# The last two tiles of an output projection, and the norms after it, in two token parts

## The chip, the core and the metric

The kernel runs on one core of a Trainium2 chip. Its engines work side by side and meet only at semaphores: TensorE (PE) multiplies into PSUM, VectorE (DVE) and ScalarE (ACT) work element by element, GpSimd (POOL) does so in SBUF alone, and SyncE (SP) issues DMA transfers. The metric is the device time of one execution in microseconds, the median of the runs.

## The reference

One inference step of two layers over 520 tokens (512 of a prompt, 8 samples), width 1024, all in float32. Layer one is a state-space mixer: normalise x, project, scan, a gated projection (w_glu), then the output projection w_out (2048 to 1024), whose result is normalised and added to x. Layer two attends over keys and values made from that x. What lies around the change is:

```
out = y @ w_out                          # y: 520 x 2048
x   = x + rms_norm(out, norm_post)       # rms_norm(v, g) = v / sqrt(mean(v*v) + eps) * g
kv  = rms_norm(x, kv_norm) @ w_kv        # 1024 to 2048
```

## The kernel before

Activations lie transposed: features on the partitions, the 520 tokens along the free dimension. Every float32 product is three products of a high and a low part (w_hi x_hi, w_hi x_lo, w_lo x_hi). Each weight block of 8 x 128 rows by 128 columns (a unit, 512 KB) is loaded by SP into one of two buffers `raw`, copied to its high part by ScalarE (`split_hi`) and subtracted to its low part by POOL (`split_lo`). A PSUM bank ends at 512 floats, so the tokens are cut into 0:256 and 256:520 (`CUTS`), and each weight row block is multiplied by one cut and then by the other.

**The gate stage** (`glu`). After two plain tiles come 14 groups of seven half-size products (`n` counts them from 0, `p` is the place in the group), each of 24 matmuls, made with sums of weight blocks and of y halves. Per product, ScalarE copies results (`move_x`, L1702 to L1710) and makes the high part of the weights three products ahead (`weights_hi`, L1691); VectorE adds results (`move`, L1835 to L1844), sums weight blocks (`sum_weights`, L1782 to L1788), makes low parts (`sum_lo`, L1794) and stores gated y (`store_y`, L1816). One of the y sums is made by POOL (`last_sum`, L1571 to L1582) with its high part by ScalarE (`last_sum_hi`, L1675), in two chunks. Each engine runs its list in the order written. Before the loop ScalarE does the second `last_sum_hi`; VectorE stores the second tile's y after product 0. At the end TensorE waits for all 56 additions and starts tile 0 of the output projection (`early_tile`), whose rows 0 to 7 and 8 to 15 need the low parts of y that VectorE makes (`low`, L1851 and L1854).

**The output projection** (`residual` as called by `ssm_out`, L2034 to L2040). Eight tiles `m` of 128 features by 520 tokens, two units each. SP loads the remaining units as buffers come free, then x in its natural layout (eight transfers of 256 KB and one of 32 KB), then the first two units of w_kv. VectorE copies each tile out (L2007), ScalarE squares it (L300), VectorE adds the squares (`fold`, L321 and L324). After the last tile TensorE adds over the features with a matrix of ones (`add_quarters`, L311): the four quarters of the tokens go to four groups of 32 partitions. ScalarE takes the root (L349), VectorE the reciprocal (L334), and TensorE spreads the result to all partitions and tokens (`spread`, L342, eight passes). For each f of the eight tiles TensorE turns x (`transpose_x`, L1982 and L1983), VectorE scales (L2017) and adds (L2024), ScalarE squares the new x (L300) and TensorE sums the squares (L311). The root of the K/V norm follows.

**The mixer** begins in a new block: reciprocal, spread, copy to SBUF (L355), then per tile k a scaling (L370), high part (L394) and low part (L364). `first_tiles` (L186) multiplies the first two K tiles together, k by k, as they come; the plain tiles (L170) follow, with VectorE's copies (L2636) and further work between.

## Time and profile before

| | |
|---|---|
| median of 3 runs | 1376.72 us (1376.39 to 1388.45) |
| profiled execution | 1376.73 us, span 1374.6 us |
| PE busy | 1269.4 us (92% of the span) |
| DVE, ACT, POOL busy | 883.5, 546.3, 480.4 us |
| granted TensorE clock, mean over the span | 0.968 |

All times of rows count from the start of the span. A busy TensorE is not one at its peak: the granted clock of a stretch says how fast it ran, 1.00 being 2.4 GHz and 0.50 being 1.2 GHz. In a timeline, the bracket behind an instruction gives how long its engine had been idle, and what released it.

### The profile page before, as it was taken

To read this page: it belongs to the slowest core of one execution; us is meant where nothing else is said; L and a number is where in the kernel's file an instruction comes from. 1 tells how busy PE (TensorE), PEld (TensorE's weight loads), DVE (VectorE), ACT (ScalarE), POOL (GpSimd) and SP (SyncE) were. 2 spreads that over 40 slices of the span, in tenths; PEclk is the share of its full clock that TensorE was granted. 3 is DMA by queue.
4 is the path that set the end of the run, shared out by engine and by line. 5 is a ranking of instruction groups with operands and counts; after the bars stand their busy time and mean duration, and the time that the engine had idled before them with its cause. 6 is when DMAs were issued, how large, how long until landed. Compare 5 with 4: busy or idle time off the path is not lost. (4 is left out here: it accounts for less than half of the span.)

```text
span 1374.6 us, 28174 instructions
## 1 busy us (share of the span) xinstructions
PE 1269.4 (92%) x11469; PEld 1191.3 (87%) x11469; DVE 883.5 (64%) x1349; ACT 546.3 (40%) x931; POOL 480.4 (35%) x286
## 2 busy tenths in 40 slices
PE   4998879989989899999999998899999899898997
PEld 3998879989889899999999996799978788788785
DVE  5886678986758776777769014671158776666632
ACT  4233342226454244444445222332355454443531
POOL 2212210000015734423434342133366667574400
PEclk9999999999999999999999997799999999999999
DMA  9578974438735334443432333225356786675501
GB/s 203 90 127 130 148 139 116 137 131 293 267 80 155 84 92 117 139 118 92 138 116 62 93 102 83 60 81 173 101 163 216 217 265 217 214 253 166 223 23 40
DMA packets 248063, 194.58 MB, mean 142 GB/s; under 512 B 44752, under 2 KB 232040, under 8 KB 247184
## 3 DMA queue, kind: packets, MB, share of 16 engines
q1 hardware_dynamic: 247152, 159.48, 44.1%
q10 hardware_dynamic: 800, 33.53, 6.9%
q8 instruction: 80, 1.31, 0.4%
q14 instruction: 31, 0.25, 0.1%
HBM read 172.60 MB, written 53.87 MB: 165 GB/s over the span
## 5 line engine op out<-in xcount | busy, mean ns | idle before, releaser
L112 POOL TENSOR_TENSOR w_lo<-raw,w_hi 128x1024 fp32r<-128x1024 f32 x84 | 203.9, 2429 | 507.5 <-ACT w_hi L107 261.2
L170 PE MATMUL acc<-act_hi,w_hi 128*128 128x256 f32 (+1 forms) x816 | 169.2, 289 | 6.6 <-PEq L488 3.7
L170 PE MATMUL acc<-act_lo,w_hi 128*128 128x256 f32 (+1 forms) x816 | 166.7, 286 | 0.0
L170 PE MATMUL acc<-act_hi,w_lo 128*128 128x256 f32 (+1 forms) x816 | 166.2, 285 | 0.0
L107 ACT ACTIVATE w_hi<-raw 128x1024 fp32r<-128x1024 f32 x88 | 93.1, 1058 | 137.2 <-PE acc L170 96.8
L170 PEld LDWEIGHTS acc<-act_hi,w_hi 128*128 128x128 f32 x816 | 128.8, 192 | 8.8 <-issue 5.6
L170 PEld LDWEIGHTS acc<-act_lo,w_hi 128*128 128x128 f32 x816 | 128.9, 192 | 0.0
L170 PEld LDWEIGHTS acc<-act_hi,w_lo 128*128 128x128 f32 x816 | 128.7, 191 | 0.0
L2539 PE MATMUL acc<-act_hi,w_hi 128*128 128x256 f32 (+1 forms) x512 | 112.1, 301 | 11.7 <-ACTq L2859 11.2
L1595 POOL TENSOR_TENSOR w_lo<-raw,w_hi 128x1024 fp32r<-128x1024 f32 x28 | 72.6, 2599 | 116.6 <-ACT w_hi L1691 116.6
L2539 PE MATMUL acc<-act_lo,w_hi 128*128 128x256 f32 (+1 forms) x512 | 104.5, 286 | 0.0
L2539 PE MATMUL acc<-act_hi,w_lo 128*128 128x256 f32 (+1 forms) x512 | 104.0, 285 | 0.0
L2539 PEld LDWEIGHTS acc<-act_hi,w_hi 128*128 128x128 f32 x512 | 80.0, 192 | 19.0 <-ACTq L2859 14.8
L1651 PE MATMUL acc<-y_sum_hi,w_hi 128*128 128x260 f32 x296 | 85.1, 288 | 6.2 <-ACT gate_a L1702 3.5
L1651 PE MATMUL acc<-y_sum_hi,w_lo 128*128 128x260 f32 x296 | 85.1, 288 | 0.0
L1651 PE MATMUL acc<-y_sum_lo,w_hi 128*128 128x260 f32 x296 | 84.7, 286 | 0.0
L2373 POOL TENSOR_SCALAR scores<-scores,prob_scale 128x384 f32<-128x384 f32 x64 | 81.1, 1267 | 6.3
L2539 PEld LDWEIGHTS acc<-act_lo,w_hi 128*128 128x128 f32 x512 | 80.9, 192 | 0.0
L2539 PEld LDWEIGHTS acc<-act_hi,w_lo 128*128 128x128 f32 x512 | 80.7, 191 | 0.0
L2656 DVE SCALAR_TENSOR_TENSOR scores<-near_distances,neg_slopes,acc 128x256 f32<-128x256 f32 x64 | 30.2, 472 | 75.5 <-PE acc L2432 75.5
L2371 POOL TENSOR_TENSOR scores<-scores 128x128 f32<-128x128 f32 x64 | 37.6, 588 | 76.7 <-DVE prob_scale L2671 76.7
L1651 PE MATMUL acc<-act_lo,w_hi 128*128 128x260 f32 x224 | 63.5, 283 | 0.0
(405 smaller groups left out, 3354.2 us busy)
## 6 DMA issues: line engine op xcount, KB each, us to landing
raw<-a_w_glu SPq DMA_DIRECT2D x64, 512.0 KB, 5.1
s_kv<-cache_kv ACTq DMA_DIRECT2D x8, 4088.0 KB, 15.8
raw<-a_w_in SPq DMA_DIRECT2D x32, 512.0 KB, 4.3
raw<-b_w_in SPq DMA_DIRECT2D x32, 512.0 KB, 4.2
q_spread<-scratch_q SPq DMA_DIRECT2D x16, 768.0 KB, 6.9
raw<-a_w_out SPq DMA_DIRECT2D x16, 512.0 KB, 3.8
raw<-w_kv SPq DMA_DIRECT2D x16, 512.0 KB, 4.1
k_rows<-cache_kv SPq DMA_DIRECT2D x32, 256.0 KB, 5.3
```

The lines of the kernel that those rows point to most:

```text
L107: act.activation(self.wh[s][:, :, :], self.mem.raw[s][:, :, :], ACT.Copy).then_inc(self.hi_ready, 1)
L112: pool.tensor_tensor(self.wl[s][:, :, :], self.mem.raw[s][:, :, :], self.wh[s][:, :, :].bitcast(F32), ALU.subtract).then_inc(self.lo_ready, 1)
L170: ins = nc.tensor.matmul(mem.acc[a][:, 256 + lo:256 + hi], w[s][:, k, :], x[:, k0 + k, lo:hi], start=first and k == 0 and i == 0, stop=las ...
L1595: pool.tensor_tensor(wl[s][:, :, :], raw[block_at(g, RAW_OF[p])][:, :, :], wh[s][:, :, :].bitcast(F32), ALU.subtract).then_inc(w_lo, 1)
L1651: ins = nc.tensor.matmul(bank_of(g, p), a[s][:, k, :], x[:, k, :], start=first and k == 0 and i == 0, stop=k == 7 and i == 2, skip_group_c ...
L2371: pool.tensor_tensor(x[:, 2, :], x[:, 2, :], x[:, 3, :], ALU.add).then_inc(scaled, 1)
L2373: pool.tensor_scalar(x[:, 0:3, :], x[:, 0:3, :], linv[:, i:i + 1], None, ALU.mult).then_inc(scaled, 1)
L2539: ins = nc.tensor.matmul(acc[a][:, 256 + lo:256 + hi], w[t % 2][:, k, :], x[:, k, lo:hi], start=k == 0 and i == 0, stop=k == 7 and i == 2)
L2656: v.scalar_tensor_tensor(x[:, 0:2, :].rearrange("p a k -> p (a k)"), near[:, r, :], slope[:, head:head + 1], src[:, 0:256], ALU.mult, ALU. ...
```

## The change

In the gate stage three places change: ScalarE does the second `last_sum_hi` after product 0's copy and the split for product 3; VectorE stores the second tile's y after product 1 instead of 0; and TensorE starts the output projection when the 55th addition and the 52nd copy are done.

The output projection is written out without loops. Tiles 0 to 5 are as before. Tiles 6 and 7 have two further weight buffers and are formed in four half-tiles: first tokens of 6, first tokens of 7, second tokens of 7, second tokens of 6. After each of the eight row blocks k of the third and fourth half-tile TensorE does a step of `first_chain`: turning x, summing squares (three `add` calls: the folded tiles, tile 6, tile 7), spreading, and summing the squares of the new x, all for the first 256 tokens. `take_root`, `invert` and `spread` have a token part h as argument and work on 64 or 66 columns in place of 130; the spread goes to banks 2 and 3 of the four auxiliary ones. Then the second part (264 tokens) goes through the same steps. While it does, the first four tiles of the K/V norm's first part are scaled and split (`early`). The rest of them is done in the mixer in the order LATE. x is loaded behind unit 7 instead of behind unit 15. ScalarE takes a root at the start of the block, into a place that is overwritten later. The K/V norm has its own result buffer `full`, and its squares and those of the output norm are summed in different banks.

```diff
+ROOTS = (slice(0, 64), slice(64, QUARTER))
+HALVES = tuple(slice(*c) for c in CUTS)
+EARLY = 4
+LATE = ((0, 4), (1, 0), (1, 1), (1, 2), (1, 3), (1, 4), (0, 5), (1, 5), (0, 6), (1, 6), (0, 7), (1, 7))
...
+    def add(self, pe, h, x, first, last):
+        lo, hi = CUTS[h]
+        n = (hi - lo) // 4
+            ins = self.nc.tensor.matmul(self.sums[rows, ROOTS[h]], self.mem.ones[:, rows],
+                                        x[:, lo + n * c:lo + n * c + n], start=first, stop=last)
...
+    def keep(self, v, h):
+        v.wait_ge(self.rstd_spread, h + 1)
+        v.tensor_copy(self.full[:, slice(*CUTS[h])], self.spread_at[h]).then_inc(self.kept, 1)
+    def scale(self, v, gains, i, f, c):
+        if i >= 2:
+            v.wait_ge(self.act_lo, i - 1)
+        v.scalar_tensor_tensor(self.tmp[f % 2][:, c], mem.xT[:, f, c], mem.vec[:, gains + f:gains + f + 1],
+                               self.full[:, c], ALU.mult, ALU.mult).then_inc(self.scaled, 1)
+    def high(self, act, first, i, f, c):
+        act.wait_ge(self.scaled, i + 1)
+        act.activation(self.mem.acth[:, first + f, c], self.tmp[f % 2][:, c], ACT.Copy).then_inc(self.act_hi, 1)
+    def low(self, v, first, i, f, c):
+        v.wait_ge(self.act_hi, i + 1)
+        v.tensor_tensor(mem.actl[:, first + f, c], self.tmp[f % 2][:, c],
+                        mem.acth[:, first + f, c].bitcast(F32), ALU.subtract).then_inc(self.act_lo, 1)
...
-            pe.wait_ge(moved, 4 * G_N)
+            pe.wait_ge(moved, 4 * G_N - 1)
+            pe.wait_ge(x_moved, 4 * G_N - 4)
...
-            last_sum_hi(1)
             for n in range(N):
                 g, p = divmod(n, 7)
                 if p in (0, 2, 4, 6):
                     move_x(n)
                 if n + 3 < N:
                     weights_hi(n + 3)
+                if n == 0:
+                    last_sum_hi(1)
...
                 move(n)
                 if n + 3 < N:
                     prepare(n + 3)
-                if n == 0:
+                if n == 1:
                     for h in range(2):
                         store_y(1, h, gb)
...
+def ssm_out(nc, mem, ten, dram):
...
+    T6, T7 = DT - 2, DT - 1
+    slot = [n % 2 for n in range(2 * T6)] + [2, 3, 0, 1]
+    x_at = [[acc[f % 2][:, 0:256] for f in range(DT)], [acc[f % 2][:, 512:776] for f in range(DT)]]
...
+            for n in range(4, 2 * DT):
+                u = n % 2
+                dn.load(sp, n, u, w[:, 8 * u:8 * u + 8, cols(n // 2)])
+                if n == 7:
+                    xp = ten["x_prompt"][0, :, :].rearrange("(c j) d -> j c d", j=L)
+                    for j in range(L):
+                        sp.dma_start(xtok[64 * (j % 2):64 * (j % 2) + 64, j // 2, :], xp[j]).then_inc(x_in, 16)
+                    sp.dma_start(xsam[:, :], ten["x_sample"][:, 0, :]).then_inc(x_in, 16)
+            nxt.load_first(sp, dn, 2 * DT)
+            for n in range(3, 2 * DT):
+                pool.wait_ge(dn.hi_ready, n + 1)
+                pool.tensor_tensor(dn.wl[slot[n]][:, :, :], mem.raw[n % 2][:, :, :],
+                                   dn.wh[slot[n]][:, :, :].bitcast(F32), ALU.subtract).then_inc(dn.lo_ready, 1)
+            nxt.split_lo_first(pool)
+        @block.tensor
+        def _(pe):
+            def half(m, h, step=None):
+                lo, hi = CUTS[h]
+                for u in range(2):
+                    n = 2 * m + u
+                    pe.wait_ge(dn.lo_ready, n + 3)
+                    wh, wl = dn.wh[slot[n]], dn.wl[slot[n]]
+                    for k in range(8):
+                        for i, (a, x) in enumerate(((wh, xh), (wh, xl), (wl, xh))):
+                            ins = nc.tensor.matmul(acc[m % 2][:, 256 + lo:256 + hi], a[:, k, :], x[:, 8 * u + k, lo:hi],
+                                                   start=u == 0 and k == 0 and i == 0, stop=u == 1 and k == 7 and i == 2)
+                        if u == 1 and k == 7:
+                            ins.then_inc(cut_done, 1)
+                        if step:
+                            step(8 * u + k)
+            def turn_x(h, f):
+                if f >= 2:
+                    pe.wait_ge(added, DT * h + f - 1)
+                to = x_at[h][f]
+                for b in range(2):
+                    ins = nc.tensor.transpose(to[:, P * b:P * b + P], xtok[:, 2 * h + b, P * f:P * f + P], mem.ident[:, :])
+                if h:
+                    ins = nc.tensor.transpose(to[:, 256:264], xsam[:, P * f:P * f + P], mem.ident[0:NS, 0:NS])
+                ins.then_inc(x_full, 1)
+            def sum_output(h):
+                nm.add(pe, h, nm.tmp[0], True, False)
+                nm.add(pe, h, nm.sq[0], False, False)
+                nm.add(pe, h, nm.sq[1], False, True)
+            def sum_x(h, f):
+                pe.wait_ge(kv.squared, DT * h + f + 1)
+                kv.add(pe, h, kv.sq[f % 2], f == 0, f == DT - 1)
+            def first_chain(s):
+                if s == 1:
+                    pe.wait_ge(x_in, 16 * (L + 1))
+                    pe.wait_ge(moved_a, 1)
+                    turn_x(0, 0)
+                if s == 3:
+                    pe.wait_ge(moved_a, 2)
+                    turn_x(0, 1)
+                if s == 4:
+                    pe.wait_ge(folded, T6)
+                    pe.wait_ge(nm.squared, DT)
+                    sum_output(0)
+                if s == 8:
+                    nm.spread(pe, 0)
+                if s >= 12 and s % 2 == 0:
+                    f = (s - 12) // 2
+                    if f + 2 < DT:
+                        turn_x(0, f + 2)
+                    if f < DT:
+                        sum_x(0, f)
+            for m in range(1, T6):
+                dn.tile(pe, m, m % 2, m // 2, xh, xl)
+            for m in (T6, T7):
+                pe.wait_ge(dn.acc_free[m % 2], m // 2 + 1)
+                half(m, 0)
+            half(T7, 1, first_chain)
+            half(T6, 1, lambda s: first_chain(16 + s))
+            kv.spread(pe, 0)
+            pe.wait_ge(nm.squared, DT + 2)
+            sum_output(1)
+            pe.wait_ge(moved_b, 2)
+            for f in range(2):
+                turn_x(1, f)
+            nm.spread(pe, 1)
+            for f in range(DT):
+                if f + 2 < DT:
+                    turn_x(1, f + 2)
+                sum_x(1, f)
+            def square(m):
+                act.wait_ge(dn.acc_free[m % 2], m // 2 + 2)
+                if m >= 2:
+                    act.wait_ge(folded, max(m - 1, 1))
+                act.activation(nm.sq[m % 2][:, :], ot[:, m, :], ACT.Square).then_inc(nm.squared, 1)
+            def high(n):
+                act.wait_ge(dn.landed[n % 2], 16 * (n // 2 + 1))
+                if n < 2 * T6:
+                    act.wait_ge(dn.unit_read, n + 1)
+                elif slot[n] < 2:
+                    act.wait_ge(dn.unit_read, n - 1)
+                act.activation(dn.wh[slot[n]][:, :, :], mem.raw[n % 2][:, :, :], ACT.Copy).then_inc(dn.hi_ready, 1)
+            def square_x(h, f):
+                act.wait_ge(added, DT * h + f + 1)
+                if f >= 2 or h:
+                    act.wait_ge(kv.summed, DT * h + f - 1)
+                act.activation(kv.sq[f % 2][:, HALVES[h]], mem.xT[:, f, HALVES[h]], ACT.Square).then_inc(kv.squared, 1)
+            def second_cut(m, done):
+                act.wait_ge(cut_done, done)
+                x = acc[m % 2][:, 512:776]
+                act.activation(nm.sq[m % 2][:, HALVES[1]], x, ACT.Square).then_inc(nm.squared, 1)
+                act.activation(ot[:, m, HALVES[1]], x, ACT.Copy).then_inc(moved_b, 1)
+            def next_high(n):
+                act.wait_ge(nxt.landed[n], 16)
+                act.wait_ge(cut_done, 3)
+                act.activation(nxt.wh[n][:, :, :], mem.raw[n][:, :, :], ACT.Copy).then_inc(nxt.hi_ready, 1)
+            act.activation(nm.root[:, 0:1], mem.cst[:, 0:1], ACT.Sqrt)
+            for n in range(3, 2 * DT):
+                high(n)
+                if n >= 4 and n % 2 == 0 and n // 2 - 2 < T6 - 1:
+                    square(n // 2 - 2)
+            square(T6 - 1)
+            for m in (T6, T7):
+                act.wait_ge(moved_a, m - T6 + 1)
+                act.wait_ge(folded, m - 1)
+                act.activation(nm.sq[m % 2][:, HALVES[0]], ot[:, m, HALVES[0]], ACT.Square).then_inc(nm.squared, 1)
+            nm.take_root(act, 0, 3)
+            for f in range(DT):
+                square_x(0, f)
+                if f == 4:
+                    second_cut(T7, 3)
+            next_high(0)
+            kv.take_root(act, 0, DT)
+            second_cut(T6, 4)
+            next_high(1)
+            for i in range(2):
+                kv.high(act, 0, i, i, HALVES[0])
+            nm.take_root(act, 1, 6)
+            kv.high(act, 0, 2, 2, HALVES[0])
+            for f in range(DT):
+                square_x(1, f)
+            kv.high(act, 0, 3, 3, HALVES[0])
+            kv.take_root(act, 1, 2 * DT)
...
+            def add_x(h, f):
+                c = HALVES[h]
+                n = c.stop - c.start
+                scaled = nm.tmp[f % 2][:, 0:n] if h else nm.tmp[1][:, 256 * (f % 2):256 * (f % 2) + n]
+                at = DT * h + f
+                if f >= 2:
+                    v.wait_ge(added, at - 1)
+                v.scalar_tensor_tensor(scaled, ot[:, f, c], mem.vec[:, V_APOST + f:V_APOST + f + 1],
+                                       nm.spread_at[h], ALU.mult, ALU.mult).then_inc(begun, 1)
+                v.wait_ge(begun, at + 1)
+                v.wait_ge(x_full, at + 1)
+                v.tensor_tensor(mem.xT[:, f, c], x_at[h][f], scaled, ALU.add).then_inc(added, 1)
+            def early(i):
+                kv.scale(v, V_KV, i, i, HALVES[0])
+                kv.low(v, 0, i, i, HALVES[0])
...
+            for m in (T6, T7):
+                v.wait_ge(cut_done, m - T6 + 1)
+                v.tensor_copy(ot[:, m, HALVES[0]], acc[m % 2][:, 256:512]).then_inc(moved_a, 1)
+            nm.invert(v, 0)
+            v.wait_ge(nm.rstd_spread, 1)
+                add_x(0, f)
+            v.wait_ge(added, DT)
+            kv.invert(v, 0)
+            kv.keep(v, 0)
+            v.wait_ge(kv.kept, 1)
+            for i in range(2):
+                early(i)
+            nm.invert(v, 1)
+            early(2)
+            v.wait_ge(nm.rstd_spread, 2)
+            for f in range(DT):
+                add_x(1, f)
+            early(3)
...
-            dn.first_tiles(pe, *xk, lambda k: pe.wait_ge(nm.act_lo, k + 1))
+            dn.first_tiles(pe, *xk, lambda k: pe.wait_ge(nm.act_lo, EARLY + LATE.index((1, k)) + 1))
...
-            nm.invert(v)
-            nm.apply(v, V_KV, 0)
+            nm.invert(v, 1)
+            for i, (h, f) in enumerate(LATE):
+                if i == 1:
+                    nm.keep(v, 1)
+                    v.wait_ge(nm.kept, 2)
+                nm.scale(v, V_KV, EARLY + i, f, HALVES[h])
+                if i:
+                    nm.low(v, 0, EARLY + i - 1, LATE[i - 1][1], HALVES[LATE[i - 1][0]])
+            nm.low(v, 0, 2 * DT - 1, DT - 1, HALVES[1])
...
-            nm.apply_hi(act, 0)
+            for i, (h, f) in enumerate(LATE):
+                nm.high(act, 0, EARLY + i, f, HALVES[h])
```

## Rows read from the trace of the kernel before

**Rows 1.** Windows: us, each engine's busy time (instructions), granted clock, DMA.

```profile
770.00:839.80 69.80, 69.75 (x581) 69.54 (x579) 7.24 (x12) 15.37 (x17) 28.95 (x12) 1.00 0.45 120
...
839.80:864.70 24.90, 17.05 (x120) 10.91 (x120) 15.78 (x20) 9.23 (x14) 2.35 (x2) 0.59 0.00 1
...
870.50:884.00 13.50, 13.39 (x90) 13.42 (x91) 8.98 (x14) 4.77 (x7) 2.41 (x1) 0.78 0.02 4
```

**Rows 2.** Timeline of TensorE: start, duration, line, operation [idle before, releaser].

```profile
847.83 2.10 PE L342 MATMUL aux<-a_out_post_rstd,ident 128*128 128x130 f32 x8
...
851.52 1.12 PE L1982 MATMUL acc<-ident,a_out_x 128*128 128x128 f32 x4 [1.58 <-DVE xT L2024]
...
852.77 0.66 PE L311 MATMUL aux<-norm_kv_sq,ones 128*32 128x130 f32 x8
...
870.61 0.77 PE L186 MATMUL acc<-act_hi,w_hi 128*128 128x256 f32 x2 [3.08 <-DVE act_lo L364]
```

**Rows 3.** Timeline of VectorE over the same stretch.

```profile
849.97 0.76 DVE L2017 SCALAR_TENSOR_TENSOR a_out_post_tmp<-xT,vec,aux 128x520 f32<-128x520 f32 x1 [3.13 <-PE aux L342]
...
850.76 0.70 DVE L2024 TENSOR_TENSOR xT<-acc,a_out_post_tmp 128x520 f32<-128x520 f32 x1
...
864.74 0.97 DVE L334 RECIPROCAL norm_kv_rstd<-norm_kv_root 128x130 f32<-128x130 f32 x1 [1.89 <-PEq L1905]
```

**Rows 4.** Timeline of ScalarE over the same stretch.

```profile
862.88 0.64 ACT L300 ACTIVATE norm_kv_sq<-xT 128x520 f32<-128x520 f32 x1 [1.20 <-DVE xT L2024]
...
864.06 0.37 ACT L349 ACTIVATE norm_kv_root<-aux,cst 128x130 f32<-128x130 f32 x1 [0.55 <-PE aux L311]
```

**Rows 5.** Timeline of TensorE, gate stage, first matmuls of products 2, 4, 5, tile 0.

```profile
462.41 0.36 PE L1651 MATMUL acc<-y_sum_hi,w_hi 128*128 128x260 f32 x1 [3.53 <-ACT gate_a L1702]
...
472.55 0.36 PE L1651 MATMUL acc<-y_sum_hi,w_hi 128*128 128x260 f32 x1 [2.62 <-DVE w_lo L1794]
...
477.01 0.29 PE L1651 MATMUL acc<-act_hi,w_hi 128*128 128x260 f32 x1
...
745.94 0.51 PE L170 MATMUL acc<-y_hi,w_hi 128*128 128x256 f32 x2 [1.46 <-DVE gate_a L1844]
...
752.15 0.48 PE L170 MATMUL acc<-y_hi,w_hi 128*128 128x256 f32 x2 [0.19 <-DVE y_lo L1854]
```

**Rows 6.** Windows of one microsecond, TensorE: busy time, granted clock, DMA.

```profile
464.00:465.00 1.00, 1.00 (x6) 0.50 0.00 0
...
475.00:476.00 1.00, 1.00 (x7) 0.50 1.14 317
...
857.00:858.00 1.00, 1.00 (x8) 0.50 0.00 0
```

**Rows 7.** Timeline of ScalarE, head of the gate stage.

```profile
460.87 1.07 ACT L1675 ACTIVATE y_sum_hi<-y_sum 128x1040 fp32r<-128x1040 f32 x1 [6.68 <-POOL y_sum L1571]
...
461.85 0.46 ACT L1702 ACTIVATE gate_a<-acc,vec 128x260 f32<-128x260 f32 x1
```

**Rows 8.** Timeline of POOL, head of the gate stage.

```profile
458.27 2.57 POOL L1571 TENSOR_TENSOR y_sum<-act_hi,y_sum_hi 128x1040 f32<-128x1040 f32 x1
...
464.52 2.41 POOL L1580 TENSOR_TENSOR y_sum<-y_sum,act_lo 128x1040 f32<-128x1040 f32 x1
```

**Rows 9.** Timeline of VectorE, gate stage, head and end.

```profile
453.96 4.63 DVE L1816 TENSOR_TENSOR y_gated<-gate_a,z_in 128x260 f32<-128x260 f32 x2
...
458.52 1.21 DVE L1794 TENSOR_TENSOR w_lo<-aux,w_hi 128x1024 fp32r<-128x1024 f32 x1
...
464.58 3.43 DVE L1786 TENSOR_TENSOR aux<-raw,raw 128x1024 f32<-128x1024 f32 x1
...
749.69 6.82 DVE L1854 TENSOR_TENSOR y_lo<-y_gated,y_hi 128x2080 fp32r<-128x2080 f32 x3
```

**Rows 10.** Timeline of ScalarE, end of the output projection.

```profile
835.13 1.06 ACT L139 ACTIVATE w_hi<-raw 128x1024 fp32r<-128x1024 f32 x1 [5.81 <-DMA raw<-w_kv]
```

**Rows 11.** Timeline of TensorE, four transposes between matmuls.

```profile
891.33 0.60 PE L2404 MATMUL aux<-ident,kT 128*128 128x128 f32 x4
```

More of the change, by code:

```diff
@@ L267, with __init__ @@
 class Norm:
-    def __init__(self, nc, mem, name, at):
+    def __init__(self, nc, mem, name, at, sums, full=False):
         def sem(x):
@@ L2906, in _ @@
                 if t < DT:
-                    nm.apply_tile_hi(act, DT, t, DT)
+                    nm.high(act, DT, 2 * DT + t, t, slice(0, TOK))
                 for m in turned_at(t):
```

250 lines of the change are left out of this document (60 added, 190 removed).

## The prediction

> **What bounds the kernel now.** I read the stretches by engine first, then the waits of TensorE, then the timelines around each edit. In the projection TensorE is never idle: 581 matmuls in 69.75 of 69.80 us at full clock, 0.120 us apiece [rows 1]. Then comes the hole that the change is about: from 839.8 the granted clock averages 0.59, and the first matmul of the next projection stands at 870.61 [rows 1, 2]. That is 30.9 us counted from the last matmul's end at 839.7, filled by a relay: copy and squares of the last tile, sum, root, reciprocal, spread, eight x additions of about 1.4 us, eight squares and sums, a second root, reciprocal and spread, and the first scaled tile [rows 2 to 4]. The second small place is the head of the gate stage, where TensorE idled 3.53 and 2.62 us, each time followed by a stretch at 0.50 of the clock [rows 5, 6]. The third is its end, 1.46 us on VectorE's last addition [rows 5]. Everything later is paced by TensorE, so what these three places return reaches the end.
>
> **Head of the gate stage.** Before, ScalarE stood at the second part of the last y sum until POOL's op of 458.27 ended, split it at 460.87, and copied the first product only at 461.85; TensorE began product 2 at 462.41 [rows 5, 7, 8]. The edit puts that copy ahead. It still needs the first gated y stored out of the same buffer, which ended at 458.59, and product 2 also needs the low part of its weights, 458.52 to 459.73 [rows 9]. So product 2 starts at 459.8, 2.65 us earlier, after an idle of 0.9 us. The third split of ScalarE ends near 460.1, its VectorE half at 461.3; the sum of 464.58 now meets an idle POOL and takes 1.23 instead of 3.43 us (VectorE, with two SBUF inputs, waited there for POOL's op that had begun 0.06 earlier [rows 8, 9]). Sum two of that pair takes 1.23: 463.9. Low part for product 4: 465.5, exactly when products 2 and 3 (24 x 0.12 = 2.87 us each) end. The wait of 2.62 us is gone too. **What is late next** is product 5. The y store that was moved behind n = 1 now stands between the low parts of 4 and 5 on VectorE. It is two ops, both with two SBUF inputs; POOL has its last three sum ops back to back there, from 462.6 to about 470.3, so each store waits for an op end, as the first store did (4.63 us for two ops whose plain time, by half of the 0.76 and 0.70 of 520 columns, is about 0.4 each [rows 3, 9]). They end at 467.8 and 470.65, the low part at 471.9. Product 4 ends at 468.4: idle 3.5 us, the size of the idle that was followed by a slow stretch. Product 5 began at 477.01 before [rows 5], now 471.95, so 5.06 us less. I take one slow stretch over it: product 4 of before needed 4.46 us (472.55 to 477.01 [rows 5]) instead of 2.87, so 1.6 us. **Gain 3.4 us**; bounds 0 (if POOL's ops take the place of every wait) and 5.1 (no slow stretch). The block loads that SP queues behind these two sums are issued about 5 us earlier with them, and are used as much earlier; no gain and no cost.
>
> **End of the gate stage.** The wait for the last addition is replaced by waits for an earlier addition and an earlier copy, which belong to products before the last. TensorE starts up to 1.46 us sooner but only the first half of the tile: the second half needs the low y that VectorE makes from 749.69 on, and it started at 752.15 with 0.19 us of idle after just this op [rows 5, 9]. **Gain 0.1 us**, bounds 0 and 0.2.
>
> **Output projection, first part.** The order by token halves costs no matmuls: 96 per tile either way, each with its own weight load now too. Its two extra weight slots take the splits of tiles 6 and 7 early enough: counted back from 839.7 in units of 48 x 0.12 = 5.76 us, the low part of unit 15, the last, is ready near 823 and wanted at 825. The nine x transfers move to behind load 7, ahead of load 8 on SP's queue. Before, they held the first w_kv split up by 5.81 us [rows 10]. The split of unit 8 is less pressed: its load is issued near 780, the split due at 787.6, the product at 793.4, and split and low part take 3.5 us, so 2.3 us may be lost unseen; only a delay of the full 5.81 past 787.6 would cost 3.5, once. Cost 0, bounds 0 and 3.5. TensorE now does inside the last two half-tiles, at full clock, what it did in the hole at half clock:
> - 16 transposes; four took 0.60 us with their drain inside such a stream [rows 11], so 0.10 to 0.15 each, I take 2.0 us in all;
> - 11 sums of eight passes; 0.66 us at half clock for 130 columns [rows 2]. With 64 columns at full clock 0.17 to 0.66; I take 0.3, so 3.3 us;
> - one spread, 2.10 us at half clock for 130 columns [rows 2]; bounds 0.5 and 2.1, I take 0.9.
>
> The half-tiles thus end 6.2 us later, at 845.9 instead of 839.7. The first tokens' chain hides behind them: root asked for at 831.3, rstd by 832.3, step 8 comes at 832.7; VectorE needs 0.82 us per x addition of 256 columns (half of 0.76 + 0.70, and fixed parts [rows 3]), TensorE offers one per 1.28 us. So only TensorE's own time counts.
>
> **Second part, from 845.9.** Spread of the K/V norm 0.9; copy and first scaling 0.85; ScalarE has the second cut's square and copy (0.8) and then the second w_kv split (1.06 [rows 10]) before the first high part. POOL then holds its 2.4 us low split while VectorE wants the low part of the first early tile, which again has two SBUF inputs: it ends near 850.6. Second early tile 851.95; the second root follows it on ScalarE, the reciprocal of 66 columns ends 852.5 (0.97 for 130 [rows 3]), its spread 853.8. TensorE has been idle about 4 us, so I put this part at half clock. There one x tile costs TensorE three transposes and a sum: four of 128 columns took 1.12 and a sum 0.66 [rows 2]; for 264 columns 0.8 + 0.45 = 1.25 us, more than VectorE's 0.85. From 853.9: first tile 0.85, six more turns at 1.25, last addition, square, sum, ScalarE's last early tile and root: 863.4. The block change (0.3, like the 864.43 to 864.74 of before) puts the reciprocal at 863.75 against 864.74 [rows 3, 4]. From there to the first matmul it was 5.87 us; with 66 columns: 0.5 reciprocal, 1.3 spread (bounds 0.9 and 1.8), 0.4 copy, scalings 0.44 twice, lows 0.42 twice, hand-overs 0.2: 4.1. First matmul 867.85 instead of 870.61: **gain 2.8 us**. The two tiles that follow took 13.4 us for 90 matmuls at clock 0.78 [rows 1]; VectorE feeds one k per 0.84, from k = 4 on 1.7 us, ahead of TensorE at half clock and equal in time at full clock. I leave them as they are.
>
> **Sum** against the profiled execution, whose own time of 1376.73 us (span 1374.6) is the median of the runs, 1376.72: 1376.7 - 3.4 - 0.1 - 2.8 = **1370.4 us**.
>
> **A rule against the change.** In the rows, the clock stayed at 0.50 through ten busy microseconds of transposes and small sums, 852 to 862, and the window mean was 0.59 [rows 1, 6]. In the half-tiles the same instructions stand between matmuls. The Trainium skill (TensorE: Matmul & The Clock Gate, the part on transposes) says that transpose mode does not count as activity for the gate. The stream with four transposes per 48 matmuls ran at full clock, but here they and the sums fill 44% of the time. By the rows alone I keep full clock, since matmuls stay the larger part; the other outcome is rival 2.
>
> **Rivals.**
> 1. *The clock stays up in the second part and over product 5.* Then the x tiles run at VectorE's 0.85 (-1.4), the spread is 0.5 shorter, the first K/V tiles need 96 x 0.12 = 11.5 instead of 13.65 (-2.1), and the gate head gives 5.1. 1370.4 - 4.0 - 1.7 = 1364.7. For: the idles are broken by short work. Against: idles of 2.62 and 3.53 us each cost a slow stretch. Chance 0.15.
> 2. *The clock falls inside the half-tiles* (slower). From step 12 of the third half-tile to step 26: 15 steps of three matmuls at +0.1 each 4.4 us, six pairs of transposes +1.8, eight sums +2.0: 8.2 us, so 1378.6. It turns the sign once it costs over 6.3 us. Against: matmuls are over half of that stretch. Chance 0.08.
> 3. *The gate head gives nothing*: the waits removed come back as one on POOL's ops. 1373.8. Or the second part, a chain of some 30 hand-overs on four engines with POOL's split in it, takes 2.8 us more: 1373.2. Together 0.19.
> 4. *The change does not do what it says*: the root or spread of the first tokens is late and TensorE waits in the half-tiles, all of the 2.8 lost and some more. 0.03.
>
> My own case has 0.55. The likeliest gives 1370.4; with the bounds of sums, spreads and product 5, and with rivals 1 and 3 mostly inside, the range is 1363.5 to 1375.5. About 1% (13.8 us) is what this kernel's runs can tell from no change: faster than that needs rival 1 and short sums too, 0.09; slower by that much needs rival 2 and more, 0.03; within, 0.88.
>
> **What would show it.** Product 2 starts about 0.9 us after product 1 ends, and the longest idle of that stage stands before product 5, on VectorE's low part. The first four half-tiles span 29 us from tile 6's start, with clock 1.00. POOL's second w_kv split lies over the first early low. The x additions of the second part are spaced 1.2 us, released by TensorE, at clock 0.50. The first K/V matmul comes about 28 us after the pace of whole tiles would have ended. Wrong would be: the third and fourth half-tile far over 18 us, a clock below 1 there, or an idle on x or weights before 828 of the old scale.

## The result, and the profile of the changed kernel

The changed kernel took 1375.09 us (median of 12 runs, 1368.06 to 1380.15), the kernel before 1383.17 us in as many runs taken beside them (1376.39 to 1388.45). The ratio is **0.9953, 95% interval 0.9937 to 0.9969**: faster by 0.47%. (The quotient of the two medians, 0.9942, lies in the same interval.) A later set of runs gave 0.9959 (0.9933 to 0.9985). As a ratio this is nearly the forecast (1370.4 to 1376.7 is 0.9954); as a time it is 4.7 us above it and 0.4 us under the top of the range, since the kernel before itself took 1383.17 us in these twelve runs and not the 1376.7 of the three that I summed from. And a gain of 0.47% is smaller than the 1% below which I had forecast that nothing could be told, with a chance of 0.88, yet its interval is clear of 1. The ratio was not reached by the steps that I had written: all three terms missed in the traces, one of them with the wrong sign.

The first lines of the page of the changed kernel:

```profile
span 1366.2 us, 28366 instructions
## 1 busy us (share of the span) xinstructions
PE 1266.4 (93%) x11589; PEld 1187.8 (87%) x11589; DVE 888.8 (65%) x1382; ACT 551.1 (40%) x954; POOL 480.3 (35%) x286
```

This profiled execution took 1368.06 us, 8.7 less than the one of before; it is the fastest of the twelve. Not all of that is the change. I cut each trace at the same instructions: first matmul of gate product 0, of the output projection's tile 0 and tile 1, of the K/V projection, and the end of its first pair of tiles. The parts outside, which hold the same code in all kernels, vary by themselves: product 0 begins between 452.1 and 460.1 us, and from the end of the first K/V pair to the end of the span it takes 482.2 to 489.1 us. The trace of before drew the longest of these, 489.1. On average it is 486.1 us in the four traces with the old output projection and 485.3 in the ten others, so what is gained ahead of it is not lost there. So parts of the trace are compared below, not spans. All in us:

| kernel | product 0 to tile 0 | product 0 to tile 1 | tile 1 to K/V | K/V pair |
|---|---|---|---|---|
| before | 292.98 | 305.82 | 111.83 | 14.85 |
| before_again | 292.73 | 305.55 | 110.80 | 13.98 |
| after | 285.53 | 301.36 | 111.04 | 14.06 |
| after_again | 285.62 | 301.45 | 111.03 | 14.11 |

The head of the gate stage gave more than forecast, its end cost something, and the output projection, where the large edit is, gave almost nothing.

**Head.** Timeline of TensorE in the changed kernel, idle time in brackets, ahead of products 2 and 5; then VectorE over the same stretch:

```profile
461.26 0.36 PE L1605 MATMUL acc<-y_sum_hi,w_hi 128*128 128x260 f32 x1 [0.52 <-DVE w_lo L1750]
...
472.98 0.36 PE L1605 MATMUL acc<-act_hi,w_hi 128*128 128x260 f32 x1 [2.86 <-DVE w_lo L1750]
```

```profile
455.83 4.15 DVE L1772 TENSOR_TENSOR y_gated<-gate_a,z_in 128x260 f32<-128x260 f32 x2
459.90 1.21 DVE L1750 TENSOR_TENSOR w_lo<-aux,w_hi 128x1024 fp32r<-128x1024 f32 x1
...
462.83 1.23 DVE L1742 TENSOR_TENSOR aux<-raw,raw 128x1024 f32<-128x1024 f32 x1
...
466.71 4.99 DVE L1772 TENSOR_TENSOR y_gated<-gate_b,z_in 128x260 f32<-128x260 f32 x2
471.62 1.21 DVE L1750 TENSOR_TENSOR w_lo<-aux,w_hi 128x1024 fp32r<-128x1024 f32 x1
```

The waits of 3.53 and 2.62 us [rows 5] are gone, the sum that took 3.43 us [rows 9] takes 1.23, and the one idle time left stands before product 5, behind the moved store. That is as forecast. But in this trace no slow stretch follows it. Windows of TensorE: stretch, its length, busy time (instructions), granted clock, DMA. The first is product 5 and what follows:

```profile
472.90:476.00 3.10, 3.02 (x25) 1.00 0.16 40
```

**End of the gate stage.** TensorE starts tile 0 without its 1.46 us of idle time and then stands before the tile's second unit; a stretch at half clock follows, where the trace of before had none.

```profile
748.18 0.62 PE L174 MATMUL acc<-y_hi,w_hi 128*128 128x256 f32 x2 [1.91 <-DVE y_lo L1810]
...
756.19 0.48 PE L174 MATMUL acc<-y_hi,w_hi 128*128 128x256 f32 x2 [0.47 <-PEq L1452]
```

```profile
748.00:751.00 3.00, 2.82 (x14) 0.56 0.03 8
```

**Output projection.** Windows over the third and fourth half-tile, and over the second part of the chain:

```profile
825.25:843.83 18.58, 18.58 (x210) 1.00 0.01 2
847.50:867.00 19.50, 11.89 (x98) 0.50 0.19 51
```

Inside the half-tiles TensorE never idles, at full clock: rival 2 did not happen. Nor does it idle in tiles 1 to 5, so x behind load 7 cost nothing, as forecast. (The Trainium skill, TensorE: Matmul & The Clock Gate, the part on transposes, says that transpose mode does not count as TensorE being busy in the same way; mixed with these matmuls it did no harm.) The second part runs at half clock, as forecast. Timeline of TensorE in it:

```profile
843.83 1.00 PE L323 MATMUL aux<-norm_kv_rstd,ident 128*128 128x64 f32 x8
...
850.18 1.98 PE L323 MATMUL aux<-a_out_post_rstd,ident 128*128 128x66 f32 x8 [3.83 <-DVE a_out_post_rstd L315]
853.21 0.69 PE L1924 MATMUL acc<-ident,a_out_x 128*128 128x128 f32 x2 [1.05 <-DVE xT L2061]
...
854.41 0.69 PE L1924 MATMUL acc<-ident,a_out_x 128*128 128x128 f32 x2
...
862.91 1.98 PE L323 MATMUL aux<-norm_kv_rstd,ident 128*128 128x66 f32 x8 [1.31 <-DVE norm_kv_rstd L315]
867.23 0.77 PE L190 MATMUL acc<-act_hi,w_hi 128*128 128x256 f32 x2 [2.35 <-DVE act_lo L347]
```

From the end of the half-tiles at 843.8 to the first K/V matmul at 867.23 it is 23.4 us; the forecast had 21.95. The x tiles are 0.87 to 0.96 us apart up to the fourth and 1.20 us from the fifth on (1.25 forecast). What is longer is the two spreads: 1.98 us each, not 1.3. With 130 columns the same eight passes had taken 2.10 us [rows 2]: half the columns, and nearly the same time. The passes follow each other every 0.21 us in either trace.

### The profile page after: what moved, and what is told of

Read it like the earlier page. It is cut to its first block and busy times, and to the rows that moved or that the text cites. A ratio compares the mean times of both kernels' runs of the same rounds, so it can differ in the third digit from the quotient of the medians.

```text
span 1366.2 us, 28366 instructions
## 1 busy us (share of the span) xinstructions
PE 1266.4 (93%) x11589; PEld 1187.8 (87%) x11589; DVE 888.8 (65%) x1382; ACT 551.1 (40%) x954; POOL 480.3 (35%) x286
## 5 line engine op out<-in xcount | busy, mean ns | idle before, releaser
L116 POOL TENSOR_TENSOR w_lo<-raw,w_hi 128x1024 fp32r<-128x1024 f32 x71 | 172.2, 2427 | 479.3 <-ACT w_hi L143 219.5
L1549 POOL TENSOR_TENSOR w_lo<-raw,w_hi 128x1024 fp32r<-128x1024 f32 x28 | 73.1, 2616 | 112.1 <-ACT w_hi L1646 112.1
L111 ACT ACTIVATE w_hi<-raw 128x1024 fp32r<-128x1024 f32 x75 | 79.3, 1058 | 77.2 <-PE acc L174 41.1
L1605 PE MATMUL acc<-act_hi,w_hi 128*128 128x260 f32 x224 | 63.2, 282 | 2.9 <-DVE w_lo L1750 2.9
```

The source lines that it names most:

```text
L111: act.activation(self.wh[s][:, :, :], self.mem.raw[s][:, :, :], ACT.Copy).then_inc(self.hi_ready, 1)
L116: pool.tensor_tensor(self.wl[s][:, :, :], self.mem.raw[s][:, :, :], self.wh[s][:, :, :].bitcast(F32), ALU.subtract).then_inc(self.lo_ready, 1)
L1549: pool.tensor_tensor(wl[s][:, :, :], raw[block_at(g, RAW_OF[p])][:, :, :], wh[s][:, :, :].bitcast(F32), ALU.subtract).then_inc(w_lo, 1)
L1605: ins = nc.tensor.matmul(bank_of(g, p), a[s][:, k, :], x[:, k, :], start=first and k == 0 and i == 0, stop=k == 7 and i == 2, skip_group_c ...
```

## Experiments

Each set of runs was timed beside the kernel before on the same chip, in five rounds (before_again in three). Its interval is about 0.002 each way (2.5 us), and 0.003 for combined, of which there are only six runs. So the parts of the traces decide, by tenths of a us, and the ratios are the witness. Each run has one trace.

### Each edit alone

before_again is the kernel before. head_only adds to it the two moves at the head, of the second y sum's high part from ahead of the loop and of the y stores:

```
-            last_sum_hi(1)
...
+                if n == 0:
+                    last_sum_hi(1)
...
-                if n == 0:
+                if n == 1:
```

tail_only adds the two waits in place of one; output_only is the changed kernel with both undone.

```
-            pe.wait_ge(moved, 4 * G_N)
+            pe.wait_ge(moved, 4 * G_N - 1)
+            pe.wait_ge(x_moved, 4 * G_N - 4)
```

> The kernel before, unchanged, to see how its stages differ between two executions. If the 4.2 us by which the changed kernel was quicker behind the second K tile, and the 1.9 us by which it was later ahead of the gate groups, are chance, then here too those two stretches move by some us against the first trace (489.1 us and 453.1 us), and the stretches of the gate stage (453.08 to 758.78, 305.7 us) and of the output projection (758.78 to 870.61, 111.8 us) stay within 0.3 us. If they come from the change, all four stay.

> The kernel before with the two reorderings at the head of the gate stage alone. Theory: product 2 starts 0.5 to 0.9 us after product 1, one idle of about 2.9 us is left before product 5 without a slow stretch, and from product 0 to tile 1 it takes 5.9 us less than 305.7, so 299.8; the whole is 6 us faster (ratio 0.9957). Rival (the forecast's sizes): the idle is followed by a slow stretch, 3.4 to 4.3 us less. Rival that the gain of the changed kernel came from elsewhere: ratio 1.000.

> The kernel before with only the wait at the end of the gate stage changed. Theory: TensorE starts tile 0 about 1.4 us sooner, idles 1.6 to 1.9 us in one piece before the second unit, and where that idle is followed by a slow stretch tile 1 starts 1.4 us later than before (307.1 us from product 0), otherwise 0 to 0.2 us sooner. Rival (the forecast): 305.6 us, no slow stretch. In the whole either lies inside the interval of the runs.

> The changed kernel with its three edits of the gate stage undone, so the output projection and the norms alone. Theory from the changed trace: tile 1 to the first K matmul 111.0 us (0.8 less than before), and the first two K tiles 0 to 0.9 us quicker with the phase of the clock; whole 1 to 2 us faster, ratio 0.9990. Forecast: 109.0 us (2.8 less). Rival that this part carries the gain: ratio 0.9960 or less.

| kernel | ratio (interval) | product 0 to tile 0 | product 0 to tile 1 | tile 1 to K/V | K/V pair |
|---|---|---|---|---|---|
| before_again | 1.0001 (0.9983 to 1.0020) | 292.73 | 305.55 | 110.80 | 13.98 |
| head_only | 0.9968 (0.9949 to 0.9988) | 287.49 | 300.32 | 111.19 | 14.58 |
| tail_only | 0.9987 (0.9971 to 1.0002) | 291.16 | 306.59 | 112.29 | 14.33 |
| output_only | 0.9977 (0.9959 to 0.9995) | 292.94 | 305.63 | 111.59 | 13.59 |

Without the head edit product 0 to tile 1 is 305.55 to 305.82 in three traces; the head edit takes **5.4 us** off it. The tail edit adds **0.9 us** (306.59), and 1.1 us on top of the head edit (301.4 in after and after_again against 300.32). At full clock I had expected tail_only 0 to 0.2 us sooner, so that theory missed too. The ratio of tail_only does not bear the cost out: 0.9987 is a gain of 1.8 us, and its interval ends at a cost of 0.3 us. The cost is read from the traces alone, and why the whole time does not show it is open. For the output section, four traces with the old code (before, before_again, head_only, tail_only) average 111.53 us from tile 1 to K/V, the six with the changed code as it is (after, output_only, no_tail, store_later, tail_filled, after_again) 111.15: **0.4 us less**, within the 1.5 us by which the four differ among themselves (I had expected before_again within 0.3 us of before here; it is 1.0 us shorter). The K/V pair averages 14.44 and 14.06, 0.4 us less. Together the traces give -5.4 + 1.1 - 0.4 - 0.4 = -5.1 us, a ratio of 0.996, inside both intervals measured. Where the clock falls in the head (next section) it is some 2.4 us less; half and half, that is -3.9 us, 0.9972, just outside the first interval and inside the second. The ratio of output_only alone asks for some 3 us where its trace shows 0.8; its interval reaches to 0.7 us, and I cannot say more of it.

### The head: a wait that sometimes slows the clock

store_later puts the y stores behind product 2 (`if n == 2:`), no_tail is the changed kernel with the old wait of the tail.

> The changed kernel with the two y stores behind product 2 and not product 1. Theory: the low part for product 5 no longer waits behind two stores that each wait for a POOL op, the idle of 2.86 us before product 5 goes, product 6 does not wait either, and product 5 starts 2.8 us sooner (15.2 us after product 0, not 18.0). Rival: the wait moves to product 6, whose second gate copy needs these stores; then 0 to 1 us is gained.

> The changed kernel with only the wait at the end of the gate stage put back. Theory: the idle before tile 0 (1.5 us) and that before its second unit (0.2 us) are apart again, the clock stays at 1.00 there, and product 0 to tile 1 takes 299.8 us, 1.4 less than the 301.2 of the changed kernel. Rival: the slow stretch of the changed kernel had another cause, then 301.2 remains.

store_later: ratio 0.9946 (0.9927 to 0.9965), product 0 to tile 0 284.52 us, 1.0 less than after and not the 2.8 of the theory. The idle time before product 5 is gone, but one of 1.13 us is left, for the split of a summed weight on POOL: the wait moves on to product 6, as the rival said, though for another cause than it named. Timeline of TensorE:

```profile
464.51 0.36 PE L1605 MATMUL acc<-y_sum_hi,w_hi 128*128 128x260 f32 x1 [0.70 <-DVE w_lo L1750]
477.37 0.36 PE L1605 MATMUL acc<-y_sum_hi,w_sum_hi 128*128 128x260 f32 x1 [1.13 <-POOL w_sum_lo L1549]
```

no_tail: ratio 0.9958 (0.9936 to 0.9979). It was meant for the tail, but shows the head in another light: the idle time before product 5 is the same as in after, and here half speed follows it. Timeline, and a window of the stretch behind it:

```profile
475.74 0.56 PE L1605 MATMUL acc<-act_hi,w_hi 128*128 128x260 f32 x1 [2.87 <-DVE w_lo L1749]
```

```profile
478.00:481.00 3.00, 3.00 (x16) 0.50 0.57 166
```

Over all traces that have this idle time (2.86 to 2.89 us), a stretch at 0.50 followed in four (no_tail, split_late, tail_filled, root_first2) and not in four (after, after_again, head_only, root_first). Product 0 to tile 1, with the tail edit in, is 301.4 to 301.7 without it and 304.1 to 304.3 with it (split_late, root_first2, where it lasted 6.8 us): 2.7 us. In no_tail, also 6.8 us, it is 302.74 against the 300.32 of head_only: 2.4 us, and not the 299.8 expected. In tail_filled, where it lasted 3.4 us, product 0 to tile 0 is 287.43 against 285.6: 1.8 us. With the old waits of 3.3 to 3.5 and 2.6 us a slow stretch stood behind each in all four traces (before, before_again, tail_only, output_only); with 1.14 us at most (store_later, combined) there was none in two. So the head edit is worth 5.4 us, or 2.7 to 3.6 where the clock falls, by the execution. The ratio of head_only, over twelve executions, gives 4.4 us, which lies between, with an interval of 1.6 to 7.0.

### The tail: the clock or the split

In the trace of no_tail tile 0 to tile 1 takes 12.8 us, in after 15.8, from a start 1.46 us earlier. Two causes can be seen in after: the half-clock stretch, and VectorE's second low y, which meets a split on POOL. Timelines of POOL and VectorE in after:

```profile
747.51 2.76 POOL L116 TENSOR_TENSOR w_lo<-raw,w_hi 128x1024 fp32r<-128x1024 f32 x1 [2.79 <-ACT w_hi L111]
```

```profile
745.72 6.80 DVE L1810 TENSOR_TENSOR y_lo<-y_gated,y_hi 128x2080 fp32r<-128x2080 f32 x3
```

The three subtractions in this row have 2080, 1560 and 520 columns. Their durations, shortest, median and longest (ns), in after and in the kernel before:

```profile
L1810 DVE TENSOR_TENSOR y_lo<-y_gated,y_hi x3: 687/2321/3950, 745.7 to 751.8; 128x2080 fp32r<-128x2080 f32 x1, 128x1560 fp32r<-128x1560 f32 x1, 128x520 fp32r<-128x520 f32 x1
```

```profile
L1854 DVE TENSOR_TENSOR y_lo<-y_gated,y_hi x3: 1776/2318/2894, 749.7 to 753.6; 128x2080 fp32r<-128x2080 f32 x1, 128x1560 fp32r<-128x1560 f32 x1, 128x520 fp32r<-128x520 f32 x1
```

Before, the second took its plain 1.78 us and the third, wanted last, met POOL's op of 753.20, timeline of POOL in the kernel before:

```profile
753.20 2.76 POOL L112 TENSOR_TENSOR w_lo<-raw,w_hi 128x1024 fp32r<-128x1024 f32 x1 [4.52 <-ACT w_hi L107]
```

With the edit the first unit ends sooner, so ScalarE splits the next weights sooner and POOL begins at 747.51, 0.4 us before VectorE's second op, which then takes 3.95 us. In all eight traces with the edit the second op takes 3.95 to 3.97 us, in the six without it 1.77 or 1.78. (The Trainium skill, SBUF — State Buffer, the section on the two separate sides, has this as a rule: a VectorE op with two SBUF inputs and a GpSimd op that reads SBUF hold an exclusive lock, and the one that starts second waits. The rows agree: 2.2 us longer, and it ends at 751.90, which is POOL's end at 750.27 and 1.6 us more, nearly the op itself.)

tail_filled takes the slow stretch away and leaves the lock. It puts matmuls that nobody reads where TensorE waited:

```
+            if u:
+                for i in range(14):
+                    self.nc.tensor.matmul(self.mem.acc[0][:, 0:256], xh[:, 0, 0:128], xh[:, i % 8, 0:256],
+                                          start=False, stop=False)
             pe.wait_ge(self.lo_ready, u + 3)
```

> The kernel after, with 14 matmuls more (256 columns each, into columns of the accumulator that nobody reads: the numbers there mean nothing) between the first unit of the first gate tile and the second, where TensorE waited 1.91 us. At 0.12 us each they take 1.7 us, so the idle time before the second unit falls to 0.2 to 0.4 us and VectorE's blocked subtraction (3.95 us) stays as it is. Theory: of what the tail costs, the wait itself is one half and the half-speed stretch that follows it is the other. The clock then stays at 1.00 through the second unit, the first unit to tile 1 takes 14.1 us where the kernel after took 15.8 (its two units at full clock, 11.7, the 1.9 and the 0.5 before tile 1), and product 0 to tile 1 some 299.7 (301.4). Rival: tile 1 waits for the split that the blocked subtraction has made late, so that the second unit only ends sooner and a longer idle time before tile 1 takes it back: 15.5 or more.

Timeline of TensorE in tail_filled:

```profile
751.93 1.81 PE L200 MATMUL acc<-y_hi 128*128 128x256 f32 x14
754.00 0.48 PE L174 MATMUL acc<-y_hi,w_hi 128*128 128x256 f32 x2 [0.26 <-DVE y_lo L1814]
...
757.79 0.51 PE L174 MATMUL acc<-y_hi,w_hi 128*128 128x256 f32 x2 [0.70 <-DVE y_lo L1814]
```

The clock stays at 1.00 in this one trace, so the slow stretch came from the wait. But tile 0 to tile 1 is 15.24 us, neither the 14.1 of the theory nor the 15.5 of the rival: a wait of 0.70 us on y_lo, which the slow clock had covered, appears inside the second unit. The same wait, 0.68 us, stands in tail_only, the one trace of seven with the 1.91 us wait in which the clock did not fall. Timeline of TensorE in tail_only:

```profile
758.55 0.51 PE L170 MATMUL acc<-y_hi,w_hi 128*128 128x256 f32 x2 [0.68 <-DVE y_lo L1855]
```

Break-even would be 12.84 + 1.46 = 14.3 us; the edit overshoots it by 0.9 us here and 1.1 in tail_only, at full clock, of which the wait for the second low is 0.7, and by 1.5 us in after, where part of the second unit ran at half clock. So the lock is the larger cause and the clock adds some 0.4 to 0.6. No run has the edit without the lock; its share is read from the waits. The ratio of tail_filled, 0.9974 (0.9954 to 0.9993), is of no help here: its head had drawn a slow stretch.

### The output chain: POOL's split, then its order

split_late moves ScalarE's split of the second w_kv block behind the first early tiles and the second root, so that POOL's part starts later:

```
-            next_high(1)
             for i in range(2):
                 kv.high(act, 0, i, i, HALVES[0])
             nm.take_root(act, 1, 6)
             kv.high(act, 0, 2, 2, HALVES[0])
+            next_high(1)
```

root_first takes the second root and reciprocal ahead of all early tiles and leaves only the scaling of tile 0 before the x additions. ScalarE's list is put in the same order; the cut shows VectorE's:

```
-            for i in range(2):
-                early(i)
             nm.invert(v, 1)
-            early(2)
+            kv.scale(v, V_KV, 0, 0, HALVES[0])
             v.wait_ge(nm.rstd_spread, 2)
             for f in range(DT):
                 add_x(1, f)
-            early(3)
+                if f == 0:
+                    kv.low(v, 0, 0, 0, HALVES[0])
+            for i in range(1, EARLY):
+                early(i)
```

> The changed kernel with ScalarE's second w_kv split behind the second root and the third early high part. Theory: POOL's low split no longer lies over the first early low (2.05 us there, plain 0.42) and the early tiles need not wait for the split's 1.06; the second reciprocal comes 2 us sooner, as does the first K matmul (tile 1 to K: 109.0 us, not 111.0). Rival: POOL's op now lies over another instruction of VectorE with two SBUF inputs, then 0 to 0.5 us.

> The changed kernel with the second root and reciprocal of the output norm ahead of all early tiles; of these one scaling stays inside the spread and one low part behind the first addition, and tiles 1 to 3 follow the additions, while TensorE and ScalarE work on the K/V norm. Theory: the idle of 3.83 us before the second spread shrinks to about 1 us, and the first K matmul comes 3 to 4 us sooner (107.5 us from tile 1). Rival: the three early tiles behind the additions take 4.1 us (1.35 each) and hold up the block's end by more than the norm's own chain, then 0 to 1 us.

split_late: ratio 0.9942 (0.9920 to 0.9964), tile 1 to K/V 109.43 us, 1.7 less than 111.15, close to the 109.0 of the theory. In after the first early low takes 2.05 us under POOL's split, here 0.43, and the idle time before the second spread is 2.20 instead of 3.83 us. Timeline of VectorE in after, then of VectorE and of TensorE in split_late:

```profile
846.30 2.05 DVE L347 TENSOR_TENSOR act_lo<-norm_kv_tmp,act_hi 128x256 fp32r<-128x256 f32 x1 [0.48 <-ACT act_hi L342]
```

```profile
854.36 0.43 DVE L347 TENSOR_TENSOR act_lo<-norm_kv_tmp,act_hi 128x256 fp32r<-128x256 f32 x1 [0.48 <-ACT act_hi L342]
```

```profile
856.62 1.98 PE L323 MATMUL aux<-a_out_post_rstd,ident 128*128 128x66 f32 x8 [2.20 <-DVE a_out_post_rstd L315]
```

root_first: ratio 0.9951 (0.9927 to 0.9975), tile 1 to K/V 110.00 us, 1.2 less. The wait before the second spread vanished, but a new one came at the end, so the rival held. Three early tiles, 1.3 us each, stand on VectorE between the last x addition and the second K/V reciprocal. Timeline of VectorE, then TensorE:

```profile
861.64 0.47 DVE L337 SCALAR_TENSOR_TENSOR norm_kv_tmp<-xT,vec,norm_kv_full 128x256 f32<-128x256 f32 x1
...
866.76 0.57 DVE L315 RECIPROCAL norm_kv_rstd<-norm_kv_root 128x66 f32<-128x66 f32 x1 [0.32 <-PEq L1873]
```

```profile
867.38 1.98 PE L323 MATMUL aux<-norm_kv_rstd,ident 128*128 128x66 f32 x8 [4.70 <-DVE norm_kv_rstd L315]
```

root_first2 removes two of them: `EARLY = 2`, the tiles (0, 2) and (0, 3) go to the head of `LATE`, (0, 4) goes behind (1, 3), and the copy of the second spread moves behind the first two (`if i == 2:`).

> As root_first (second root and reciprocal ahead of the early K tiles), but two of the first four K tiles are no longer formed early: EARLY is 2, the other two follow in the loop. Theory: VectorE's early tiles, 1.3 us each, held the second reciprocal 4.1 us behind its root, so two of them fewer bring it and the first K matmul 2.5 us forward: tile 1 to the first K matmul about 107.4 (110.0 in root_first, 111.0 in the kernel after). Part of it comes back in the loop, where VectorE now forms two half-tiles more at 0.87 us each: tile 1 to the end of the first K pair 122.5 to 123.5 (124.5 in root_first, 125.2 in the kernel after). Rival: the chain from the second squares over root, reciprocal and spread is the bound, and the early tiles hold nothing: 109.5 to 110, and the loop gives 1.7 us back, 125 or more.

Ratio 0.9938 (0.9916 to 0.9960). Tile 1 to K/V is **106.92 us**, 4.2 less than the changed kernel, and the K/V pair 14.77, so of the 1.7 us that the rival wanted back in the loop at most 0.7 came. The idle time before the last spread is 1.31 us again. The second spread, with no idle time ahead of it now, runs at full clock and takes 1.11 us, not 1.98. Timeline of TensorE:

```profile
850.68 1.11 PE L323 MATMUL aux<-a_out_post_rstd,ident 128*128 128x66 f32 x8
...
863.04 1.98 PE L323 MATMUL aux<-norm_kv_rstd,ident 128*128 128x66 f32 x8 [1.31 <-DVE norm_kv_rstd L315]
867.36 0.77 PE L190 MATMUL acc<-act_hi,w_hi 128*128 128x256 f32 x2 [2.35 <-DVE act_lo L347]
```

### The gains together

after_again is the changed kernel once more; combined is root_first2 with the stores behind product 2 and the old wait at the tail.

> The kernel after once more. Its ratio to the kernel before is 0.995 within 0.002. The head shows an idle time under 3 us before product 5 and no stretch at half clock, the tail an idle time of 1.9 us before the second unit; product 0 to tile 1 is 301.4 within 1 us, tile 1 to the first K matmul 111.0 within 0.5. If what happened in the head was chance, a stretch at half clock stands there and product 0 to the first tile is 3 to 5 us longer.

> root_first2, with the tail edit undone and the stores of y behind product 2 instead of product 1. Theory: the gains of the three places add. Product 0 to the first tile 286 (head edit, and the stores out of the way of the first sums), the first tile to tile 1 12.8 without a wait of over 1.5 us (15.8 with the tail edit), so product 0 to tile 1 about 299; tile 1 to the end of the first K pair 123. From product 0 to there 422 where the kernel after took 426.5 and the kernel before 432.5: a ratio of 0.992 to the kernel before, 0.003 below the kernel after. Rival: the clock falls somewhere in the head again, as it did in both looks with the tail edit undone or the split moved, which costs 2.5 to 3 us: ratio 0.994 to 0.995, no better than the kernel after.

The later traces, cut at the same instructions:

| kernel | product 0 to tile 0 | product 0 to tile 1 | tile 1 to K/V | K/V pair |
|---|---|---|---|---|
| no_tail | 289.93 | 302.74 | 111.02 | 13.61 |
| store_later | 284.52 | 300.43 | 111.03 | 14.63 |
| tail_filled | 287.43 | 302.67 | 111.21 | 14.35 |
| split_late | 288.31 | 304.13 | 109.43 | 13.71 |
| root_first | 285.88 | 301.72 | 110.00 | 14.53 |
| root_first2 | 288.45 | 304.29 | 106.92 | 14.77 |
| combined | 286.07 | 298.75 | 106.89 | 14.15 |

after_again repeated the trace of after to 0.1 us in every part (first table), ratio 0.9959. combined: **0.9924 (0.9894 to 0.9954)**, 1363.48 us against 1366.87 of after_again and 1374.72 of the kernel before on the same chip. Product 0 to tile 1 298.75, tile 1 to K/V 106.89, K/V pair 14.15: 419.8 us in all, against 426.6 in after_again and 430.3 in before_again. The gains add by the traces (6.8 us below the changed kernel, 422 forecast, 419.8 found). The two ratios' intervals overlap, so the runs by themselves do not prove it faster than the changed kernel; that it is faster than the kernel before they do. VectorE's low y has its plain durations again:

```profile
L1809 DVE TENSOR_TENSOR y_lo<-y_gated,y_hi x3: 1774/2317/2891, 744.9 to 748.8; 128x2080 fp32r<-128x2080 f32 x1, 128x1560 fp32r<-128x1560 f32 x1, 128x520 fp32r<-128x520 f32 x1
```

## Why the forecast was right in its total and wrong in its terms

**Head: forecast -3.4, measured -5.4, or -2.7 to -3.6 where the clock fell.** The relay went as written: product 2 after 0.5 us of idle time (0.9 forecast), the sum at 1.23 us, product 4 without a wait, the store between POOL's last three sums. The idle time before product 5 is 2.86 us (3.5 forecast), because the two stores began 0.7 us sooner behind product 0 than I had them, and took 4.99 us, not 5.15. So even the bound of 5.1 without a slow stretch was 0.3 us short. The step "I take one slow stretch over it" is what failed as a statement about every execution: it happened in four of eight. I had taken it as certain from two idle times of before, and priced it at 1.6 us; where it comes it costs 1.8 to 2.7.

**Tail: forecast -0.1, bounds 0 and 0.2; measured +0.9 to +1.5 in the traces.** The step that failed is the bound at 0. I moved TensorE's start and saw that its next wait would take the gain back, but left out what else starts sooner with it: ScalarE's and POOL's split of the next weights, which moves under VectorE's second low. That is a lock moved onto the path, though I had used the same lock twice at the head. The second omission is the clock: an idle time of 1.46 us ahead of tile 0 was followed by no slow stretch in six traces, one of 1.91 us in the middle was in six of seven.

**Output projection: forecast -2.8, measured -0.4 (-0.8 with the K/V pair).** The mechanism was right, link by link, even POOL's split over the first early low; two sizes were not. The spread of 66 columns at half clock took 1.98 us twice where I had 1.3, outside my bounds of 0.9 and 1.8: 1.4 us. I had scaled 2.10 us by columns, but the eight passes come 0.21 us apart with 66 columns as with 130, each with a weight load of the same size; that the load sets this pace is likely, but no run varies it. The half-tiles took 6.7 us more than plain ones (tile 1 to their end 87.6 us, 80.9 before) instead of 6.2: 0.5 us. The two add to 1.9 of the 2.4 us missed; 0.3 more is that the one trace of before, from which I summed, lies that much above the mean of its code.

**The sum, and what could be told.** -6.3 us forecast, -5.1 by the traces (with the head at full clock), -6.5 by the ratio. Two errors of +2 and +1.2 us stood against one of -2: that the total came out is luck. The base was wrong as well: I took 1376.7 us, the median of three runs from 1376.39 to 1388.45, and twelve runs gave 1383.17, so that the time of 1375.09 us is inside the range by 0.4 us only. The last step that failed is the 1% (13.8 us) that "this kernel's runs can tell from no change", which I gave no reason for: twelve runs a side told a gain of 6.5 us to within 2.2, so "within", at 0.88, meant a change that the runs do show. Rivals 2 and 4 did not happen; rival 3, in its second form (a longer second part), did, at half its size, and rival 1's first half (no slow stretch over product 5) did in half of the executions.

## What to carry to other kernels

Removing a wait moves everything that was released behind it: list what each other engine will now start sooner, and look for a lock that it meets. A chain that is split into token parts is worth less than its halves suggest, since short operations have a floor that does not halve, and its order decides: put the root and the reciprocal that the next link needs ahead of work that only uses the time (here 4.2 us, where the split itself had given 0.4). Where parts of a trace vary by themselves by more than the effect, cut it at fixed instructions and take several.

## What the runs showed that I had not expected

The same idle time of 2.87 us was followed by a stretch at half clock in four executions and not in four, and the stretch then lasted 3.4 us once and 6.8 us three times: the clock after a wait is not a function of the wait alone. Fourteen matmuls whose result nobody reads, put into a wait of 1.91 us, kept the clock at 1.00 (one trace). And eight passes of 66 columns took 1.98 us at half clock and 1.11 at full, against 2.10 for 130 columns at half clock.
